# Low products among the high ones in the feature panels, four blocks behind

## The chip, the cores and the metric

The kernel runs on one core of one Trainium2 chip. The metric is the device time of one execution, in microseconds (us). The profile is one execution recorded by the hardware; its times are us from the start of its span unless marked ns.

## What is computed

Two transformer-like blocks over 256 tokens of 2048 features, all in fp32. The first has two attention layers (a banded and dilated mixture, then a neighbourhood attention), the second a mixer layer (pooling, a gated delta rule, a linear recurrence) and a convolutional feed-forward network (FFN) of three times the width. By far the most arithmetic lies in the products of activations with weight matrices:

```python
def _layer_ab(x, ln, w_in, sink, w_out):
    proj = _rmsnorm(x, ln) @ w_in          # 2048 x 6656
    ...
    return x + y @ w_out
def _layer_c(x, ln, w_in, rpb, w_out):
    proj = _rmsnorm(x, ln) @ w_in          # 2048 x 8192
    ...
    return x + y @ w_out
def conv_ffn(h, w_up, conv_w, w_down):
    up = h @ w_up                          # 2048 x 12288
    gate, val = jnp.split(up, 2, axis=-1)
    gate = causal_dwconv(gate, conv_w)
    return (jax.nn.gelu(gate) * val) @ w_down
```

## The kernel before

TensorE gets its operands in the type fp32r. Each weight w and each activation x is split into a high half, rounded to that type, and a low half, what is left, and a product is built of three: high with high, high weight with low activation, low weight with high activation. The high halves of weights are made by ScalarE (a copy into `w_hi`, L437), the low halves by VectorE (`raw` minus `w_hi` into `w_lo`, L910).

Weights come in panels of 512 columns, each in four chunks of 1024 x 256 weights (1 MB). A chunk goes through the same stations every time: SyncE loads it into `raw[:, c]` (four buffers, each free once its low half has been made), ScalarE copies it to `w_hi[:, c % 2]`, VectorE writes `w_lo[:, c % 2]`, TensorE multiplies. `w_hi` and `w_lo` have two buffers each; `split` waits on `w_used`, which TensorE raises at the end of each chunk, before a buffer is written again. Semaphores `hi_ready` and `lo_ready` count the halves that are made.

There are two kinds of panel. In a *token panel* and in `deproject` (L1738 to L1750), activations are the stationary operand and 512 weight columns stream: all products are 512 columns wide (L1659, L1660, L1664 and L1741, L1742, L1746). In a *feature panel* (`panel`), weights are stationary: 128 x 128 of them are loaded (the weight load, PEld), and activations stream. There the high weights meet `x[:, k, :, :]`, high and low activation side by side, 512 columns (L1686), and the low weights meet the high activation only, `x[:, k, 0, :]`, 256 columns (L1696). The result is in PSUM: `out(j)` is one bank of 512 columns; its second half collects what ScalarE and VectorE later add to the first.

`panel` goes through its four chunks `c`; `h = c // 2` is the output half, `r = c % 2` the half of the 2048 input features. In each chunk TensorE does 16 high products (j is which 128 output features, k which 128 input features), in the order q, j, k, and then 16 low products in the order j, k, after a wait on `lo_ready`. 57 panels of the kernel are of this kind, 228 chunks in all: 11 of 13 in the first attention layer, 12 of 16 in the second, 10 in the mixer layer and 24 in the FFN. Hooks put other work among these: `ready` waits for the activations of a quarter, `within` runs after eight high products, `amid` after sixteen, `between` at the end of a chunk.

Each engine's list is written out in order by the program; there is no scheduler. What TensorE waits for stands in its list ahead of all the products behind it.

Of the kernel before, what the change touches and what calls it, by code (L numbers as in the profile page):

```python
# [24 lines left out]
P = 128  # L25
S = 256
# [24 lines left out]
AT_OUT2 = AT_IN2 + N_IN2  # L51
AT_FFN = AT_OUT2 + N_OUT
IN2_GATES = 3584


OUT2_ORDER = (0, 3, 1, 2)
# [57 lines left out]
def program(nc, a):  # L114

    ctx = ExitStack()
    with ctx:
# [8 lines left out]
        act_x = sb("act_x", [P, NK, 2, S], FR)  # L126
        act_hi, act_lo = act_x[:, :, 0, :], act_x[:, :, 1, :]
        raw = sb("raw", [P, 4, QK, PANEL])
        w_hi = sb("w_hi", [P, 2, QK, PANEL], FR)
# [1516 lines left out]
        def _(pe):  # L1646
# [20 lines left out]
                    if between:  # L1667
                        between(c)

            def panel(gp, x, between=None, ready=None, within=None, amid=None, after_out=False, flip=0):  # L1670


                for c in range(4):
                    h, r = c // 2, c % 2
                    if r == 0 and after_out:
                        pe.wait_ge(evacuated, 2 * gp - 2 + 2 * h)
                    elif r == 0 and gp > 0:
                        pe.wait_ge(evacuated, 2 * gp - 1 + h)
                    out = lambda j: acc[:, h ^ flip, j * PANEL:(j + 1) * PANEL]
                    pe.wait_ge(hi_ready, 4 * gp + c + 1)  # L1680
                    for q in range(2):
                        if ready and h == 0:
                            ready(2 * r + q)
                        for j in range(2):
                            for k in range(4 * q, 4 * q + 4):
                                mm(out(j), wide(w_hi[:, c % 2])[:, k, j * P:(j + 1) * P],  # L1686
                                   x[:, 8 * r + k, :, :].rearrange("p a s -> p (a s)"),
                                   start=(r == 0 and k == 0), stop=False, skip_group_check=True)
                        if within and q == 0:
                            within(c)  # L1690
                    if amid:
                        amid(c)
                    pe.wait_ge(lo_ready, 4 * gp + c + 1)
                    for j in range(2):
                        for k in range(8):
                            ins = mm(out(j)[:, 0:S], wide(w_lo[:, c % 2])[:, k, j * P:(j + 1) * P],  # L1696
                                     x[:, 8 * r + k, 0, :], start=False, stop=(r == 1 and k == 7),
                                     skip_group_check=True)
                    ins.then_inc(w_used, 1)
                    if between:  # L1700
                        between(c)
# [111 lines left out]
            def first_of(k, gp0=0):  # L1813

                def ready(quarter):
                    pe.wait_ge(lo_act, 4 * k + quarter + 1)

                def within(c):
                    if k in (1, 3) and c == 0:
                        turn_summed(k, gp0, 3)  # L1820

                def amid(c):
                    if k == 2 and c == 0:
                        turn_summed(k, gp0, 3)
                    if k == 0 and c == 2:
                        turn_params()
                    if c == (3 if k == 0 else 2 if k == 2 else 1):
                        spread_scale(k)
                return {"ready": ready, "within": within, "amid": amid, "after_out": k > 0}
# [67 lines left out]

            def attention_layer(layer):
                if layer == 0:
                    panel(0, act_x, **first_of(0))  # L1900
                    for p in range(1, N_AB - 1):
                        hook = attend(0, AB_FIRST_HEAD[p]) if p in AB_FIRST_HEAD else None
                        if p == 2:
                            pe.wait_ge(params_ready, 1)
                        if p in AB_BY_TOKEN:
                            token_panel(p, flipped(p, AB_BY_TOKEN), hook)
                        else:
                            panel(p, act_x, hook, flip=flipped(p, AB_BY_TOKEN), after_out=p - 1 in AB_BY_TOKEN)
                    panel(N_AB - 1, act_x, finish(0))
                else:  # L1910
                    panel(AT_C, act_x, **first_of(1, AT_OUT_AB))
                    panel(AT_C + 1, act_x)
                    token_panel(AT_C + 2, 0)
                    for r in range(2):
                        for i, (_, _, head) in enumerate(C_SIX):
                            p = 6 * r + 3 + i
                            hook = None if head is None else attend(1, 8 * r + head)
                            if p in C_BY_TOKEN:
                                token_panel(AT_C + p, flipped(p, C_BY_TOKEN), hook)
                            else:  # L1920
                                panel(AT_C + p, act_x, hook, flip=flipped(p, C_BY_TOKEN),
                                      after_out=p - 1 in C_BY_TOKEN)
                    panel(AT_C + N_C - 1, act_x, finish(1))
# [317 lines left out]
```

## Time and profile before

| | |
|---|---|
| time, median of 3 runs | 2105.36 us (2105.15 to 2105.58) |
| span of the profiled execution | 2103.4 us, its own time beside 2105.36 |
| TensorE (PE) busy | 2087.7 us, 99% |
| weight loads (PEld) busy | 1812.4 us, 86% |
| VectorE (DVE) busy | 1319.0 us, 63% |
| ScalarE (ACT) busy | 963.3 us, 46% |
| GpSimd (POOL) busy | 135.8 us, 6% |
| data moved | 387.36 MB, 184 GB/s |

How to read it: the busy time of PE counts overlapping products once, from the start of one to its modelled end, so a product that lasts 389 ns may have a successor that starts 227 ns after it. The distance from start to start is called a slot below. PEld is the load of the next stationary operand; it overlaps the product before. The label after an arrow (`<-`) is what an idle time ended with.

### The profile page before, as it was taken

The page shows a single profiled execution, that of the slowest core. Times are in us where ns is not written, and L with a number is a line of the kernel's source. Part 1 is how long each engine was busy: PE and PEld are TensorE (multiplying, and loading weights), DVE is VectorE, ACT ScalarE, POOL GpSimd, SP SyncE. Part 2 cuts the span into 40 slices and gives each one's busy share as a digit, 9 for nine tenths or more (in the row PEclk, how much of TensorE's full clock was granted, in tenths as well). Part 3 has the DMA queues.
Part 4 walks back from the last instruction along what each step waited for, and adds up shares of the span by engine and source line. Part 5 has one row for each costly group of instructions (what it writes and reads, how often), then busy time and mean ns, then how long its engine had stood idle before and what let it go on. Part 6 is the DMA issues. An engine that isn't in the chain of part 4 may idle for free.

```text
span 2103.4 us, 28345 instructions
## 1 busy us (share of the span) xinstructions
PE 2087.7 (99%) x11399; PEld 1812.4 (86%) x11399; DVE 1319.0 (63%) x1390; ACT 963.3 (46%) x1005; POOL 135.8 (6%) x78
## 2 busy tenths in 40 slices
PE   9999999999999999999999999999999999999998
PEld 8888888888888888888888888888888888888887
DVE  5666566565556567567788655776447765467655
ACT  5444445444444446545667344355334343334443
POOL 0000000000011000020000400002100021000310
PEclk9999999999999999999999999999999999999999
DMA  9755555656655666545554046555555555656553
GB/s 315 238 183 174 188 170 186 196 181 186 188 183 180 188 180 232 196 158 180 162 184 156 21 154 204 183 189 191 193 190 193 186 188 192 200 181 199 181 200 121
DMA packets 318077, 387.36 MB, mean 184 GB/s; under 512 B 9402, under 2 KB 251531, under 8 KB 317707
## 3 DMA queue, kind: packets, MB, share of 16 engines
q1 hardware_dynamic: 309419, 373.93, 55.1%
q10 hardware_dynamic: 8544, 11.77, 1.6%
q8 instruction: 89, 1.46, 0.3%
q14 instruction: 25, 0.20, 0.0%
HBM read 383.58 MB, written 4.69 MB: 185 GB/s over the span
## 4 chain that ended last, share of the span: by engine, by line
PE 96%; DVE 2%; ACT 1%; DMA 1%; issue 0%; SPq 0%; DVEq 0%; ACTq 0%
PE acc L1686 39%; PE acc L1696 20%; PE acc L1746 8%; PE acc L1741 8%; PE acc L1742 8%; PE acc L1660 2%; PE acc L1659 2%; PE acc L1664 2%; PE aux L1846 1%; PE aux L1872 1%; PE aux L1857 1%; DMA raw<-in_w_in_ab 1%; PE aux L2062 1%; PE aux L2022 1%; PE aux L1774 1%; DVE w_lo L910 0%
## 5 line engine op out<-in xcount | busy, mean ns | idle before, releaser
L910 DVE TENSOR_TENSOR w_lo<-raw,w_hi 128x2048 fp32r<-128x2048 f32 x346 | 802.5, 2320 | 545.6 <-ACT w_hi L437 545.5
L437 ACT ACTIVATE w_hi<-raw 128x2048 fp32r<-128x2048 f32 x346 | 662.0, 1913 | 685.7 <-PE acc L1696 309.9
L1686 PE MATMUL acc<-act_x,w_hi 128*128 128x512 f32 x2112 | 512.9, 395 | 2.5 <-ACT w_hi L437 2.4
L1686 PEld LDWEIGHTS acc<-act_x,w_hi 128*128 128x128 f32 x2112 | 391.0, 189 | 80.9 <-ACT w_hi L437 2.3
L1686 PE MATMUL acc<-ff_x,w_hi 128*128 128x512 f32 x1536 | 366.6, 391 | 0.0
L1686 PEld LDWEIGHTS acc<-ff_x,w_hi 128*128 128x128 f32 x1536 | 282.4, 188 | 54.7
L1696 PEld LDWEIGHTS acc<-act_x,w_lo 128*128 128x128 f32 x2112 | 270.4, 191 | 10.8 <-DVE w_lo L910 0.9
L1696 PE MATMUL acc<-act_x,w_lo 128*128 128x256 f32 x2112 | 274.9, 283 | 0.1
L1696 PEld LDWEIGHTS acc<-ff_x,w_lo 128*128 128x128 f32 x1536 | 196.9, 191 | 7.5
L1696 PE MATMUL acc<-ff_x,w_lo 128*128 128x256 f32 x1536 | 199.4, 283 | 0.0
L1741 PE MATMUL acc<-w_hi,act_x 128*128 128x512 f32 x464 | 181.0, 390 | 0.8 <-DVE act_x L1391 0.8
L1742 PE MATMUL acc<-w_hi,act_x 128*128 128x512 f32 x464 | 180.6, 389 | 0.0
L1746 PE MATMUL acc<-w_lo,act_x 128*128 128x512 f32 x464 | 114.6, 389 | 0.0
L1741 PEld LDWEIGHTS acc<-w_hi,act_x 128*128 128x128 f32 x464 | 87.1, 188 | 19.2 <-DVE act_x L1391 1.2
L1746 PEld LDWEIGHTS acc<-w_lo,act_x 128*128 128x128 f32 x464 | 87.1, 188 | 18.1
L1742 PEld LDWEIGHTS acc<-w_hi,act_x 128*128 128x128 f32 x464 | 87.1, 188 | 17.9
L1741 PE MATMUL acc<-w_hi,ff_x 128*128 128x512 f32 x256 | 100.2, 391 | 0.0
L1742 PE MATMUL acc<-w_hi,ff_x 128*128 128x512 f32 x256 | 99.7, 389 | 0.0
L437 ACT ACTIVATE proj<-acc 128x512 f32<-128x512 f32 x67 | 39.9, 596 | 119.4 <-PE acc L1696 113.7
L1640 POOL CAST act_x<-ff_gate x12 | 38.2, 3186 | 758.4 <-DVE ff_gate L1433 758.4
L565 ACT ACTIVATE work<-work,small 128x256 f32<-128x256 f32 (+1 forms) x64 | 29.5, 462 | 104.6 <-DVE small L1071 55.1
L957 DVE TENSOR_TENSOR proj<-acc,proj 128x512 f32<-128x512 f32 x66 | 45.6, 690 | 49.1 <-ACT proj L437 49.0
(311 smaller groups left out, 1818.5 us busy)
## 6 DMA issues: line engine op xcount, KB each, us to landing
raw<-in_ffn_up SPq DMA_DIRECT2D x96, 1024.0 KB, 5.1
raw<-in_w_in_c SPq DMA_DIRECT2D x64, 1024.0 KB, 5.7
raw<-in_w_in_ab SPq DMA_DIRECT2D x52, 1024.0 KB, 5.1
raw<-in_ffn_down SPq DMA_DIRECT2D x48, 1024.0 KB, 5.0
raw<-in_w_in SPq DMA_DIRECT2D x40, 1024.0 KB, 5.2
raw<-in_w_out_ab SPq DMA_DIRECT2D x16, 1024.0 KB, 5.1
raw<-in_w_out_c SPq DMA_DIRECT2D x16, 1024.0 KB, 5.1
raw<-in_w_out SPq DMA_DIRECT2D x16, 1024.0 KB, 5.0
```

What stands on the lines that cost most here:

```text
L437: copy = lambda out, in_, **k: nc.scalar.activation(out, in_, ACT.Copy, **k)
L910: tt(w_lo[:, c % 2], raw[:, c], w_hi[:, c % 2].bitcast(F32), ALU.subtract).then_inc(lo_ready, 1)
L957: tt(out, halves(h ^ flip)[:, :, 0, :], out, ALU.add).then_inc(summed, 1)
L1640: copy(hi, y).then_inc(ff_val, 1)
L1659: mm(out(t), x(act_hi, k, t), w_hi[:, c % 2, k, :], start=(c == 0 and k == 0), stop=False)
L1660: mm(out(t), x(act_lo, k, t), w_hi[:, c % 2, k, :], start=False, stop=False)
L1664: ins = mm(out(t), x(act_hi, k, t), w_lo[:, c % 2, k, :], start=False, stop=(c == 3 and k == QK - 1))
L1686: mm(out(j), wide(w_hi[:, c % 2])[:, k, j * P:(j + 1) * P], x[:, 8 * r + k, :, :].rearrange("p a s -> p (a s)"), start=(r == 0 and k == 0) ...
L1696: ins = mm(out(j)[:, 0:S], wide(w_lo[:, c % 2])[:, k, j * P:(j + 1) * P], x[:, 8 * r + k, 0, :], start=False, stop=(r == 1 and k == 7), sk ...
L1741: mm(out(t), x(hi, k, t), w_hi[:, c % 2, k, :], start=(c == 0 and k == 0), stop=False)
L1742: mm(out(t), x(lo, k, t), w_hi[:, c % 2, k, :], start=False, stop=False)
L1746: ins = mm(out(t), x(hi, k, t), w_lo[:, c % 2, k, :], start=False, stop=(c == 3 and k == QK - 1))
```

## The change

`panel` gets an argument `lag`, 4 unless given. The 16 high and 16 low products of a chunk are put in the same order q, j, k, and the low product of block n - lag follows the high one of block n. The wait on `lo_ready` moves to just before the first low product, after five high ones. After the sixteenth high product (and `amid`) the last `lag` low ones follow. With `lag=16` the order is two phases as before, except that the low products go in the order q, j, k; the very first panel is called so. Each product, its operands and the two PSUM banks are the same.

```diff
+LAG = 4
...
-            def panel(gp, x, between=None, ready=None, within=None, amid=None, after_out=False, flip=0):
+            def panel(gp, x, between=None, ready=None, within=None, amid=None, after_out=False, flip=0, lag=LAG):
...
+                    blocks_of = [(j, 4 * q + k) for q in range(2) for j in range(2) for k in range(4)]
...
                     pe.wait_ge(hi_ready, 4 * gp + c + 1)
-                    for q in range(2):
-                        if ready and h == 0:
-                            ready(2 * r + q)
-                        for j in range(2):
-                            for k in range(4 * q, 4 * q + 4):
-                                mm(out(j), wide(w_hi[:, c % 2])[:, k, j * P:(j + 1) * P],
-                                   x[:, 8 * r + k, :, :].rearrange("p a s -> p (a s)"),
-                                   start=(r == 0 and k == 0), stop=False, skip_group_check=True)
-                        if within and q == 0:
-                            within(c)
+                    for n in range(16):
+                        if ready and h == 0 and n % 8 == 0:
+                            ready(2 * r + n // 8)
+                        high_block(n)
+                        if within and n == 7:
+                            within(c)
+                        if n == lag:
+                            pe.wait_ge(lo_ready, 4 * gp + c + 1)
+                        if n >= lag:
+                            low_block(n - lag)
                     if amid:
                         amid(c)
-                    pe.wait_ge(lo_ready, 4 * gp + c + 1)
-                    for j in range(2):
-                        for k in range(8):
-                            ins = mm(out(j)[:, 0:S], wide(w_lo[:, c % 2])[:, k, j * P:(j + 1) * P],
-                                     x[:, 8 * r + k, 0, :], start=False, stop=(r == 1 and k == 7),
-                                     skip_group_check=True)
+                    if lag == 16:
+                        pe.wait_ge(lo_ready, 4 * gp + c + 1)
+                    for n in range(16 - lag, 16):
+                        ins = low_block(n)
                     ins.then_inc(w_used, 1)
...
-                    panel(0, act_x, **first_of(0))
+                    panel(0, act_x, lag=16, **first_of(0))
```

## Rows read from the trace of the kernel before

**Rows 1.** The page, busy time of TensorE and its granted clock in 40 slices.
```profile
PE 2087.7 (99%) x11399; PEld 1812.4 (86%) x11399; DVE 1319.0 (63%) x1390; ACT 963.3 (46%) x1005; POOL 135.8 (6%) x78
...
PEclk9999999999999999999999999999999999999999
```
**Rows 2.** The page, chain that ended last, by line; then the waits of TensorE.
```profile
PE acc L1686 39%; PE acc L1696 20%; PE acc L1746 8%; PE acc L1741 8%; PE acc L1742 8%; PE acc L1660 2%; PE acc L1659 2%; PE acc L1664 2%; PE aux L1846 1%; PE aux L1872 1%; PE aux L1857 1%; DMA raw<-in_w_in_ab 1%; PE aux L2062 1%; PE aux L2022 1%; PE aux L1774 1%; DVE w_lo L910 0%
...
PE acc L1686 <- ACT w_hi L437: 2.4, 2, 2.1
```
**Rows 3.** The page, groups by line: busy us, mean ns of one, idle before.
```profile
L1686 PE MATMUL acc<-act_x,w_hi 128*128 128x512 f32 x2112 | 512.9, 395 | 2.5 <-ACT w_hi L437 2.4
```
**Rows 4.** Timeline of an FFN chunk: start us, length us, engine, line, operation, count.
```profile
1604.67 3.82 PE L1686 MATMUL acc<-ff_x,w_hi 128*128 128x512 f32 x16
...
1606.83 2.29 DVE L910 TENSOR_TENSOR w_lo<-raw,w_hi 128x2048 fp32r<-128x2048 f32 x1 [2.68 <-ACT w_hi L437]
...
1608.33 2.08 PE L1696 MATMUL acc<-ff_x,w_lo 128*128 128x256 f32 x16
...
1610.24 3.14 PE L1686 MATMUL acc<-ff_x,w_hi 128*128 128x512 f32 x13
```
**Rows 5.** Timeline of TensorE, all-wide products right behind a narrow run.
```profile
338.42 0.40 PE L1741 MATMUL acc<-w_hi,ff_x 128*128 128x512 f32 x1
...
339.58 0.39 PE L1742 MATMUL acc<-w_hi,ff_x 128*128 128x512 f32 x1
...
341.84 0.39 PE L1742 MATMUL acc<-w_hi,ff_x 128*128 128x512 f32 x1
```
**Rows 6.** Timeline of VectorE and TensorE around a standstill before wide products.
```profile
821.42 4.48 DVE L910 TENSOR_TENSOR w_lo<-raw,w_hi 128x2048 fp32r<-128x2048 f32 x2
...
823.75 2.12 PE L1746 MATMUL acc<-w_lo,ff_x 128*128 128x512 f32 x8 [0.83 <-DVE w_lo L910]
825.71 0.40 PE L1741 MATMUL acc<-w_hi,ff_x 128*128 128x512 f32 x1
...
826.18 0.39 PE L1741 MATMUL acc<-w_hi,ff_x 128*128 128x512 f32 x1
...
828.44 0.39 PE L1741 MATMUL acc<-w_hi,ff_x 128*128 128x512 f32 x1
```
**Rows 7.** Line L1696 at 1602.77 (first narrow product), then at 1603.5: ns min/median/max.
```profile
L1696 PE MATMUL acc<-ff_x,w_lo x1: 278/278/278, 1602.8 to 1602.8; 128*128 128x256 f32 x1
...
L1696 PE MATMUL acc<-ff_x,w_lo x3: 283/283/283, 1603.2 to 1603.5; 128*128 128x256 f32 x3
```
**Rows 8.** Timeline of VectorE and TensorE where w_lo comes latest within its chunk.
```profile
36.72 2.28 DVE L910 TENSOR_TENSOR w_lo<-raw,w_hi 128x2048 fp32r<-128x2048 f32 x1
...
36.86 3.96 PE L1686 MATMUL acc<-act_x,w_hi 128*128 128x512 f32 x16
...
911.43 2.29 DVE L910 TENSOR_TENSOR w_lo<-raw,w_hi 128x2048 fp32r<-128x2048 f32 x1 [1.16 <-ACT w_hi L437]
...
911.55 3.88 PE L1686 MATMUL acc<-act_x,w_hi 128*128 128x512 f32 x16 [0.25 <-ACT w_hi L437]
...
1047.85 3.82 PE L1686 MATMUL acc<-act_x,w_hi 128*128 128x512 f32 x16
...
1053.41 3.82 PE L1686 MATMUL acc<-act_x,w_hi 128*128 128x512 f32 x16
...
1054.01 2.28 DVE L910 TENSOR_TENSOR w_lo<-raw,w_hi 128x2048 fp32r<-128x2048 f32 x1
...
1057.88 2.28 DVE L910 TENSOR_TENSOR w_lo<-raw,w_hi 128x2048 fp32r<-128x2048 f32 x1
...
1058.98 3.82 PE L1686 MATMUL acc<-act_x,w_hi 128*128 128x512 f32 x16
...
1862.86 2.28 DVE L910 TENSOR_TENSOR w_lo<-raw,w_hi 128x2048 fp32r<-128x2048 f32 x1
...
1864.28 3.82 PE L1686 MATMUL acc<-ff_x,w_hi 128*128 128x512 f32 x16
```

More of the change, by code:

```diff
@@ new lines, in high_block, with low_block @@
+                    def high_block(n):
+                        j, k = blocks_of[n]
+                        mm(out(j), wide(w_hi[:, c % 2])[:, k, j * P:(j + 1) * P],
+                           x[:, 8 * r + k, :, :].rearrange("p a s -> p (a s)"),
+                           start=(r == 0 and k == 0), stop=False, skip_group_check=True)
+                    def low_block(n):
+                        j, k = blocks_of[n]
+                        return mm(out(j)[:, 0:S], wide(w_lo[:, c % 2])[:, k, j * P:(j + 1) * P],
+                                  x[:, 8 * r + k, 0, :], start=False, stop=(r == 1 and k == 7),
+                                  skip_group_check=True)
```

## The prediction

> **What bounds the kernel now.** The page comes first: TensorE is busy 2087.7 of 2103.4 us, with a granted clock in the highest tenth in every slice (the 2.4 GHz level) [rows 1]. The chain that ended last confirms it: 39% of it lies in L1686 (the high products, 512 columns, "wide" here), 20% in L1696 (the low ones, 256 columns, "narrow"), and nearly all the rest in other lines of TensorE [rows 2]. Waits of TensorE are the third view: the longest in total is 2.4 us [rows 2]. So almost nothing is to be had from a wait, and anything that TensorE newly waits for is paid in full. What remains is the slot of each product, from its start to the start of the next. The groups by line give the counts, 2112 wide ones over act_x [rows 3], 1536 over ff_x and as many narrow, in 228 chunks of 16 + 16. Busy times there overlap (mean 395 ns a wide one), so slots have to be taken from starts in the timeline.
>
> A chunk of the FFN [rows 4]: wide ones start at 1604.67 and narrow ones at 1608.33, the next chunk at 1610.24. That is 3.66 / 16 = 229 ns a wide slot, 1.91 / 16 = 119.4 ns a narrow one, 5.57 us a chunk. These means hide a pattern, for which I looked at single products:
> - In a settled run of wide products a slot is 227 ns: 339.58 to 341.84 is ten in 2.26 us [rows 5].
> - The five slots after a narrow run are 232 ns: 338.42 to 339.58 is 1.16 us [rows 5]. That is 5 x 5 = 26 ns (unrounded) that each chunk pays.
> - After TensorE stood still for a low half, it was slow for longer: eight wide slots from 823.75 to 825.71, 245 ns each (the first is some 335), while 826.18 to 828.44 is ten of 226 [rows 6]. So the excess of 5 ns isn't made by the operands or the width of a product. It is a condition that TensorE gets into and out of.
> - The first narrow product after wide ones lasts 278 ns, the later ones 283 [rows 7]. By the timeline the later slots are 120 ns, so the first is about 115; I take 114, a little of rounding included (estimate). The second is already at 119.
>
> A narrow product without the excess thus costs 114, a wide one 227, and a chunk without any excess would be 16 x 341 = 5.46 us against 5.57.
>
> **The change part by part.** It adds and removes no product, load, copy, transfer or semaphore. Each chunk keeps its wait for the high half and its wait for the low half. It moves 12 of 16 narrow products among the wide ones: W0 to W4, then N0 W5 N1 W6 ... N10 W15, then N11 to N15. Of 228 chunks 224 change; the four of the first panel keep the old order.
>
> *The slots.* I read the excess as a backlog: something behind each product (its load, its issue) can keep a pace slower than 120 ns but faster than 227, and while it is behind, each slot costs 5 to 6 ns. The pace can be estimated from [rows 4, 5]: 16 narrow slots of 120 and 5 wide of 232 are 3.08 us for 21 products, 147 ns each (estimate). A lone narrow slot of 114 then leaves 33 ns of backlog, and the wide slot behind it works off 227 - 147 = 80, so the excess lasts 0.4 of that slot and costs 2 ns. An interleaved pair is 114 + 229 = 343 ns. No row shows a narrow product between two wide ones, so this is bounded: from below by 114 + 227 = 341 (no excess), from above by 120 + 232 = 352 (both with the excess), the far end of [rows 4, 5]. I take 343 since the mean pace of a pair, 171 ns a product, lies on the settled side of the estimated 147.
> The tail N11 to N15 costs 114 + 119 + 3 x 120 = 593. Its backlog is about 5 x 27 = 135 ns, gone in 1.6 wide slots at 85 ns each, so W0 to W4 of the next chunk cost 5 x 227 + 10 = 1145.
> Before: 16 x 227 + 26 + 114 + 119 + 14 x 120 = 5571 ns, which is the 5.57 of [rows 4]. After: 1145 + 11 x 343 + 593 = 5511. Saved: 60 ns x 224 = 13.4 us.
>
> *The earlier wait for the low half.* N0 waits for w_lo after W4 instead of after W15, 11 slots or 2.5 us earlier. VectorE is in time in most chunks: in [rows 4] it starts w_lo at 1606.83, done at 1609.12, for a chunk that starts at 1610.24. N0 is wanted 5 x 232 = 1.16 us after W0. I compared every end of w_lo with that; four chunks are late [rows 8]:
> - the chunk at 36.86: w_lo done at 36.72 + 2.28 = 39.00, N0 wanted at 36.86 + 1.16 + 0.14 (this run of 16 is that much longer than the usual 3.82) = 38.16. With 0.05 us from the end of w_lo to the product (821.42 + 2.28 = 823.70 to 823.75 [rows 6]) that is 0.89 us;
> - 911.55: done 913.72, wanted 912.77 (0.06 us longer): 1.00 us;
> - 1047.85 and 1053.41: the second is the worse, done 54.01 + 2.28 = 56.29, wanted 54.57: 1.77 us for both together, as the first wait already delays the second chunk. What is next late, the chunk at 1058.98 (done 1060.16, wanted 1060.14), is covered by it.
> The sum is 3.7 us, plus four restarts of TensorE at 0.14 us (335 instead of 227 for one slot, and the excess in those behind it, [rows 6]) = 4.2 us. Behind the waiting load stand W5 and everything after it in TensorE's order; behind those ScalarE's next copy to w_hi, which waits for the end of the chunk. The next in line are 11 FFN chunks like one another: w_lo done at 1862.86 + 2.28 = 1865.14, N0 wanted at 1864.28 + 1.16 = 1865.44 [rows 8]. They have 0.3 us to spare, less 0.12 if TensorE becomes 60 ns a chunk faster. I cost them at nothing; without that cover it would be some 0.1 us x 11.
>
> *Edits at nothing.* The end of a chunk still signals w_used, so copies to w_hi, evacuations and the loads into raw keep their order; the w_hi copy that releases w_lo at 1606.83 [rows 4] is 3.4 us ahead of its chunk. The turns and the scale product inside first panels keep their place among the wide products.
>
> Sum: 2103.4 - 13.4 + 4.2 = 2094.2 us of span. The three runs have a median of 2105.36, 2.0 above the profiled span, so the time is 2096.2.
>
> The Trainium skill has another sum. Its page TensorE: Matmul & The Clock Gate, section Back-to-back issue gap, gives N / 2.4 + 2.5 ns for a product alone: 216 + 109 = 325 ns a pair in whatever order, so no gain; the rows have 227 and 120, and its sum cannot explain the excess of either. The same page, section LDWEIGHTS, has a load of 128 columns at 107 ns, about the time of a narrow product; that is the first rival.
>
> **The rivals.**
> 1. *The load fills the narrow slot, in any order.* The load of the next product starts just after the present one starts, so one load always has to fit into a narrow slot. Then what the first narrow product gains, the product behind it gives back: 120 + 227 = 347. For it: the second narrow slot is already 119. Against it: the load can't be behind after the standstill of [rows 6], and there the wide slots are slow too. The chunk is 1145 + 11 x 347 + 593 = 5555, 3.6 us saved in all, against 4.2 of waits: 2106.0.
> 2. *Slower: each narrow product brings the excess on at once, and one wide product doesn't end it.* It takes five wide ones to be rid of it [rows 5] and only one narrow one to get it. Then all pairs cost 352 and W0 to W4 keep their 26: 1161 + 3872 + 593 = 5626, +12.3 us, with the waits +16.5: 2121.9. It decides from 348.5 ns a pair on, where nothing is saved any more and the waits alone are left.
> 3. *Nothing is in excess in the new order:* 341 a pair, no slow start: 1135 + 3751 + 593 = 5479, -20.6 + 4.2: 2089.0. The fast end of the forecast.
> 4. *VectorE becomes the bound.* Its work stands in order, so each late w_lo would delay its evacuations too. Share busy 63% [rows 1] and 0.3 us to spare in the next chunks speak against it; +3 us at most on the forecast.
>
> **How the numbers follow.** Forecast (pairs below 345, cases 3 and 4 with it) 0.52; rival 1 (345 to 348.5) 0.24; rival 2 0.24. A difference below 0.2% (4.2 us) can't be told from none here. Faster than 2101.2 needs 37 ns a chunk, a pair under 345: 0.52. Slower than 2109.6 needs a pair over 348.5: 0.24. The rest, 0.24, is the same. The range goes down to case 3, 2089, and up past rival 1 into the mildest part of rival 2, 2112 (349.5 a pair); its full price is left out.
>
> **What would show it.** In the profile after: a chunk of 5.51 us from first wide product to first wide product; narrow products among wide ones lasting 278 ns, not 283, and wide ones 389 to 391, not 395; TensorE idle for w_lo in about four places, 3.7 us in sum, all in the places named. Pairs of 347 show rival 1; 350 and more, with 283 and 394, rival 2. The prediction is wrong if the pair is above 345, or if the waits for w_lo are over 10 us.

## The result, and the profile after

| | time, median | ratio to before |
|---|---|---|
| before | 2105.26 us (2105.11 to 2105.58) | |
| after | 2121.53 us (2119.79 to 2121.58) | 1.0076 (1.0064 to 1.0087) |

The change makes the kernel 16.3 us slower. The forecast was 2096.2 with a range up to 2112; the time is that of rival 2, 2121.9. The page of after, its busy times, its chain by line and its groups (L1685 is now the high product, L1691 the low one):

```profile
span 2119.7 us, 28345 instructions
...
PE 2099.6 (99%) x11399; PEld 1807.1 (85%) x11399; DVE 1319.2 (62%) x1390; ACT 963.4 (45%) x1005; POOL 135.5 (6%) x78
...
PE acc L1685 38%; PE acc L1691 20%; PE acc L1759 8%; PE acc L1754 7%; PE acc L1755 7%; PE acc L1660 2%; PE acc L1661 2%; PE acc L1665 2%; PE aux L1859 1%; PE aux L1885 1%; DVE w_lo L911 1%; PE aux L1870 1%; DMA raw<-in_w_in_ab 1%; PE aux L2075 1%; PE aux L2035 1%
...
L1685 PE MATMUL acc<-act_x,w_hi 128*128 128x512 f32 x2112 | 685.9, 399 | 4.4 <-ACT w_hi L438 2.5
L1691 PE MATMUL acc<-act_x,w_lo 128*128 128x256 f32 x2112 | 501.3, 281 | 2.8 <-DVE w_lo L911 2.7
```

The count of products is that of [rows 1] and the other engines are busy for as long as there. TensorE is busy for 11.9 us more, so most of the loss is neither a wait nor another engine. The mean high product lasts 399 ns against 395 [rows 3]. (The 685.9 against 512.9 us of busy time there says nothing: a low product now lies over each end of a high one, and no successor of the same line does.) The clock is not it: the granted clock is 0.999 in the mean of the profiled run, the 2.4 GHz level as in [rows 1].

A chunk of the FFN in the timeline of TensorE (start us, length us, engine, line, operation, count) shows where the time is:

```profile
1611.21 1.32 PE L1685 MATMUL acc<-ff_x,w_hi 128*128 128x512 f32 x5
1612.37 0.28 PE L1691 MATMUL acc<-ff_x,w_lo 128*128 128x256 f32 x1
1612.49 0.40 PE L1685 MATMUL acc<-ff_x,w_hi 128*128 128x512 f32 x1
...
1616.26 0.76 PE L1691 MATMUL acc<-ff_x,w_lo 128*128 128x256 f32 x5
1616.85 0.86 PE L1685 MATMUL acc<-ff_x,w_hi 128*128 128x512 f32 x3
```

The chunk lasts 1616.85 - 1611.21 = 5.64 us against 5.57 [rows 4]. Its first five wide slots are 1.16 us, as before [rows 5]; the 11 pairs take 1616.26 - 1612.37 = 3.89 us, 354 ns each. But not all chunks do this. Another one of the same trace:

```profile
1327.42 1.32 PE L1685 MATMUL acc<-ff_x,w_hi 128*128 128x512 f32 x5
1328.58 0.28 PE L1691 MATMUL acc<-ff_x,w_lo 128*128 128x256 f32 x1
...
1332.39 0.75 PE L1691 MATMUL acc<-ff_x,w_lo 128*128 128x256 f32 x5
1332.98 0.86 PE L1685 MATMUL acc<-ff_x,w_hi 128*128 128x512 f32 x3
```

Here 11 pairs take 3.81 us, 346.4 each, and the chunk 5.56 us, no more than before. Taking the starts of all products of both traces, I summed each of the 228 chunks of after and set it against the same chunk of before. There are two rhythms. In one, six slots repeat exactly: narrow 113, wide 233, narrow 117, wide 241, narrow 120, wide 236, together 1060 ns or 353.3 a pair. The other comes in two forms of the same mean: in 22 chunks four slots repeat, 117, 231, 112, 233, in 29 chunks the narrow slots are 116 or 117 and the wide ones 230; both are 346.5 to 346.8 a pair. Nearly every chunk keeps to one rhythm from its first pair to its last.

Which rhythm a chunk takes can be read from its fourth and fifth wide slot, right ahead of N0 (the first narrow product; W0 is the first wide one). Behind a narrow run the wide slots go 233, 236, 228, 232, 231, then 227. Where N0 comes behind 236, 228 or behind 228, 233 (each within 1 ns; a chunk whose slots start 230, 231, 236, 228, 233, for example), the pairs run at 347: 51 of 51 chunks. Behind any other two, mostly 232, 231 or 227s, none does (173 chunks). The same rule, formed on this trace, also parts the run in which the low products read `w_hi` (below): 50 and 174 chunks, no exception. So the rhythm hangs on how far TensorE is in its slow slots when the first narrow product comes; the reason for that is open.

| chunks | count | against before, us |
|---|---|---|
| rhythm of 353 ns a pair | 166 | +11.7 (70.6 ns each) |
| rhythm of 347 | 51 | -0.4 (-7.9 ns each) |
| N0 waits for `w_lo` | 4 | +3.9 |
| a wait for `act_x`, then one for `w_hi` | 1 | +1.4 |
| first panel, and two chunks with transposes (L1787) among their pairs | 6 | +0.1 |

That is 16.7; other lines give 0.4 back, and the difference of the spans is 16.3. Summed by product over the whole kernel, high slots grew from 842.5 to 865.6 us and low slots fell from 438.0 to 431.6.

The waits of TensorE for `w_lo` (in total, times, longest), and three of the four products that waited:

```profile
PE acc L1691 <- DVE w_lo L911: 2.7, 4, 0.9
...
39.15 0.39 PE L1691 MATMUL acc<-act_x,w_lo 128*128 128x256 f32 x1 [0.78 <-DVE w_lo L911]
...
1057.29 0.39 PE L1691 MATMUL acc<-act_x,w_lo 128*128 128x256 f32 x1 [0.56 <-DVE w_lo L911]
...
1063.69 0.38 PE L1691 MATMUL acc<-act_x,w_lo 128*128 128x256 f32 x1 [0.48 <-DVE w_lo L911]
```

The +1.4 is a wait that the prediction did not have. The products at L1787 (transposes, the `amid` hook) stand after the sixteenth high product. ScalarE and VectorE make `act_x` from them, and the ninth wide product of the next chunk needs it. Before (L1774 there), then after:

```profile
902.79 1.04 PE L1774 MATMUL aux<-ident,proj 128*128 128x128 f32 x8
903.58 2.15 PE L1696 MATMUL acc<-act_x,w_lo 128*128 128x256 f32 x16
903.87 1.57 ACT L437 ACTIVATE act_x<-aux,params 128x256 fp32r<-128x256 f32 x4 [2.53 <-PE aux L1774]
...
905.58 2.68 PE L1686 MATMUL acc<-act_x,w_hi 128*128 128x512 f32 x11
```
```profile
908.34 1.04 PE L1787 MATMUL aux<-ident,proj 128*128 128x128 f32 x8
...
909.13 0.72 PE L1691 MATMUL acc<-act_x,w_lo 128*128 128x256 f32 x4
909.42 1.57 ACT L438 ACTIVATE act_x<-aux,params 128x256 fp32r<-128x256 f32 x4 [4.04 <-PE aux L1787]
909.69 1.32 PE L1685 MATMUL acc<-act_x,w_hi 128*128 128x512 f32 x5
...
912.73 0.50 PE L1685 MATMUL acc<-act_x,w_hi 128*128 128x512 f32 x1 [0.54 <-DVE act_x L1038]
...
917.10 1.39 PE L1685 MATMUL acc<-act_x,w_hi 128*128 128x512 f32 x5 [0.80 <-ACT w_hi L438]
```

From the transposes to the next chunk it was 905.58 - 902.79 = 2.79 us, now it is 1.35: sixteen narrow products gave cover, four do so now. The ninth wide product stands 0.54 us for `act_x`, and ScalarE is so much later with the next `w_hi` that TensorE waits 0.80 us for it instead of 0.25 [rows 8].

### The profile page after: what moved, and what is told of

It reads as the page before. It is cut to its first block, busy times and chain, and to the rows that moved or that the text cites. A ratio compares the mean times of both kernels' runs of the same rounds, so it can differ in the third digit from the quotient of the medians.

```text
span 2119.7 us, 28345 instructions
## 1 busy us (share of the span) xinstructions
PE 2099.6 (99%) x11399; PEld 1807.1 (85%) x11399; DVE 1319.2 (62%) x1390; ACT 963.4 (45%) x1005; POOL 135.5 (6%) x78
## 4 chain that ended last, share of the span: by engine, by line
PE 94%; DVE 3%; ACT 1%; DMA 1%; issue 1%; SPq 0%; DVEq 0%; ACTq 0%
PE acc L1685 38%; PE acc L1691 20%; PE acc L1759 8%; PE acc L1754 7%; PE acc L1755 7%; PE acc L1660 2%; PE acc L1661 2%; PE acc L1665 2%; PE aux L1859 1%; PE aux L1885 1%; DVE w_lo L911 1%; PE aux L1870 1%; DMA raw<-in_w_in_ab 1%; PE aux L2075 1%; PE aux L2035 1%
## 5 line engine op out<-in xcount | busy, mean ns | idle before, releaser
L1685 PE MATMUL acc<-act_x,w_hi 128*128 128x512 f32 x2112 | 685.9, 399 | 4.4 <-ACT w_hi L438 2.5
L1691 PE MATMUL acc<-act_x,w_lo 128*128 128x256 f32 x2112 | 501.3, 281 | 2.8 <-DVE w_lo L911 2.7
L1685 PE MATMUL acc<-ff_x,w_hi 128*128 128x512 f32 x1536 | 499.2, 397 | 0.0
L1685 PEld LDWEIGHTS acc<-act_x,w_hi 128*128 128x128 f32 x2112 | 389.7, 188 | 89.0 <-ACT w_hi L438 1.9
L1691 PEld LDWEIGHTS acc<-act_x,w_lo 128*128 128x128 f32 x2112 | 367.6, 189 | 17.0 <-DVE w_lo L911 5.4
L1691 PE MATMUL acc<-ff_x,w_lo 128*128 128x256 f32 x1536 | 369.2, 281 | 0.0
L1685 PEld LDWEIGHTS acc<-ff_x,w_hi 128*128 128x128 f32 x1536 | 282.3, 188 | 61.2
L1691 PEld LDWEIGHTS acc<-ff_x,w_lo 128*128 128x128 f32 x1536 | 269.9, 189 | 9.1
```

Source lines behind the costliest of these rows:

```text
L1685: mm(out(j), wide(w_hi[:, c % 2])[:, k, j * P:(j + 1) * P], x[:, 8 * r + k, :, :].rearrange("p a s -> p (a s)"), start=(r == 0 and k == 0) ...
L1691: return mm(out(j)[:, 0:S], wide(w_lo[:, c % 2])[:, k, j * P:(j + 1) * P], x[:, 8 * r + k, 0, :], start=False, stop=(r == 1 and k == 7), s ...
```

## Experiments

All were run beside the kernel before, which took 2105.1 to 2105.2 us each time. Slots are medians over all chunks of a trace, from starts of single products. Runs without a ratio below were timed once. The first theory was that a slot is too short for the load of 128 stationary columns that lies in it, the second that it is a matter of the number of instructions in a time, the third that something else of the new order does it (the order q, j, k, the PSUM banks, the read of `w_lo`). A load lies in the slot of the product ahead of its own.

**The order alone, and half the pairs.**

```diff
-LAG = 4
+LAG = 16
```


> The changed kernel with lag 16 in all panels: two phases again, and of the change only the order q, j, k of the low products is left. Every theory: the order of low products among themselves costs nothing, 2105.3 us (within 1). Narrow slots 114, 119, 120 ..., wide ones 233, 236, 228, 232, 231, 227 ... as before. If it is nearer to 2121, the interleaving is not the cause and all theories fall.

2105.2 us, ratio 1.000 (0.9991 to 1.001). The new code with all low products behind the high ones costs nothing, so the order q, j, k of the low ones is acquitted.

```diff
-LAG = 4
+LAG = 8
```


> Lag 8 in place of 4: seven interleaved pairs a chunk in place of eleven, the low product now in the same PSUM bank as the high one before it, and the low half wanted four slots (0.9 us) later. If the cost is one of each interleaved pair: +69 ns a chunk x 7/11 = +44, x 224 = +9.8 us, and waits of under 1 us: 2115 to 2116. If the waits for the low half were the larger part: under 2110. If writing to alternate PSUM banks is what costs: 2106, with pairs of 347 or less.

2116.08 us, ratio 1.0052 (1.0035 to 1.0069), as expected for a price of each pair. The seven pairs of a chunk average 352 ns in 217 of the 228 chunks, which cost 42 ns a chunk more than in before. With lag 4 the products of a pair write different PSUM banks, with lag 8 the same one, and the cost of a pair stayed: changing the bank is not the cause.

**The read of w_lo.** The low products read `w_hi`, with the same wait for the low half.

```diff
-                        return mm(out(j)[:, 0:S], wide(w_lo[:, c % 2])[:, k, j * P:(j + 1) * P],
+                        return mm(out(j)[:, 0:S], wide(w_hi[:, c % 2])[:, k, j * P:(j + 1) * P],
```


> The changed kernel, but the low products take their stationary operand from the high half, which has long been made; the low-weight correction is left out (the high part is added twice). The wait for the low half is still in the list. Widths, loads and order are those of the change, so slots stay as they are. If that wait still stands (it does here), nothing changes: 2121.5; this run tells whether reading w_lo behind VectorE's writing of it has a part in the slots. Every theory: 2121.5 within 1; a theory that the reads of w_lo collide with anything: clearly less.

2120.67 us, ratio 1.0074 (1.0059 to 1.009): the same as after. So it is not TensorE reading `w_lo` behind VectorE's writing of it. VectorE still writes `w_lo` here, so its writing as such was not taken away.

**Smaller loads.** In the kernel after, the high products load 64 of 128 stationary columns (all but the first of each sum), so that half of the output features of these panels is left out:

```diff
+                        m = P if r == 0 and k == 0 else P // 2
-                        mm(out(j), wide(w_hi[:, c % 2])[:, k, j * P:(j + 1) * P],
+                        mm(out(j)[0:m], wide(w_hi[:, c % 2])[:, k, j * P:j * P + m],
```


> The changed kernel, but every high product of the feature panels (but the first of each accumulation) loads and multiplies 64 stationary columns in place of 128; so half of the outputs of these panels is left out. The products stream as many columns as before. Load theory (the load that falls into a narrow slot is late, and its lateness passes to the wide product behind): the load in a narrow slot is halved, so pairs fall from 352 to 341 and the time by 11 x 11 ns x 224 = 27 us, to 2094. Switch theory (each wide product behind a narrow one costs more, whatever is loaded) and pace theory (the excess hangs on the number of instructions in a time): pairs stay at 352, 2121.

2093.13 us. Timeline of TensorE:

```profile
1603.65 0.28 PE L1692 MATMUL acc<-ff_x,w_lo 128*128 128x256 f32 x1
1603.76 0.39 PE L1686 MATMUL acc<-ff_x,w_hi 128*64 128x512 f32 x1
...
1606.37 0.28 PE L1692 MATMUL acc<-ff_x,w_lo 128*128 128x256 f32 x1
```

Eight pairs in 2.72 us, 340 each: no excess is left in a pair, with every product and every streamed column in its place. The number of instructions is the same, so the second theory, which was also mine behind the forecast, is out. The edit halves the high products together with their loads. But the slot that lost its excess is the narrow one (113), whose own product still has 128 columns; what changed for it is the load that lies in it. (The kernel before with high loads of 64 was not run, so what the order alone is worth at these loads is known by slots only.) Now the low products alone load 64, in the order of after:

```diff
-                        return mm(out(j)[:, 0:S], wide(w_lo[:, c % 2])[:, k, j * P:(j + 1) * P],
+                        return mm(out(j)[0:P // 2, 0:S], wide(w_lo[:, c % 2])[:, k, j * P:j * P + P // 2],
```


> The changed kernel, but every low product loads and multiplies 64 stationary columns in place of 128; half of the low-weight correction is left out. Load theory: these loads fall into wide slots, where there is room, so interleaved pairs stay at 352; only the five narrow slots in a row at the end gain 5 ns each, 5 us in all: 2116 to 2121. Switch and pace theory: 2121 too. If pairs fall to 341 here and not in the run with halved high loads, a product is slowed by its own load and not by the next one's.

2105.25 us, 11 below what the load theory asked for. The narrow slot still holds the full load of the wide product, yet pairs went from 353 to 347 (117.5 + 229) in 206 chunks, and to 340 (112 + 228) in four. The first chunk here is one of the four:

```profile
1601.71 0.28 PE L1691 MATMUL acc<-ff_x,w_lo 128*64 128x256 f32 x1
...
1605.45 0.74 PE L1691 MATMUL acc<-ff_x,w_lo 128*64 128x256 f32 x5
1606.03 1.32 PE L1685 MATMUL acc<-ff_x,w_hi 128*128 128x512 f32 x5
1607.19 0.28 PE L1691 MATMUL acc<-ff_x,w_lo 128*64 128x256 f32 x1
...
1611.00 0.74 PE L1691 MATMUL acc<-ff_x,w_lo 128*64 128x256 f32 x5
```

Eleven pairs in 3.74 us, and in the next chunk in 3.81: one code, two rhythms. The same edit in the kernel before:

> The kernel before (two phases), but every low product loads and multiplies 64 stationary columns in place of 128; half of the low-weight correction is left out. Load theory, now: what falls into a narrow slot is late when it is 128 columns, and the lateness is carried on until slack in wide slots has worked it off. Here 15 of 16 narrow slots hold a load of 64 columns: they fall from 120 to 114, and the five wide slots behind the run (26 ns) lose their excess but for the one load of 128 in the last narrow slot: 84 to 110 ns a chunk, 19 to 25 us: 2080 to 2086. A theory in which the excess comes from the run of short products as such (switch, pace): 2105.

2084.64 us. Narrow slots are 113.4 ns from the third on (the first two 118 and 116), and the chunk goes from 5567 to 5474 ns:

```profile
1600.32 3.81 PE L1686 MATMUL acc<-ff_x,w_hi 128*128 128x512 f32 x16
1603.97 1.99 PE L1696 MATMUL acc<-ff_x,w_lo 128*64 128x256 f32 x16
```

The wide products after this clean run still take 233, 236, 229, 232, 231. Only its last slot holds a load of 128, and the whole 26 ns are there; so the excess is not a backlog that grows with the length of the run. Whether that one slot brings it on or the return to loads of 128 does isn't parted here. In the run with high loads of 64, where the last narrow slot holds 64 and the four ahead of it 128, 10 of the 26 ns are left (229, 226, 229, 231, 230). Between this kernel and the last one only the order differs (with the waits that it brings), and it is worth 20.6 us.

**No narrow products.** The low ones stream 512 columns, interleaved (they add the product of two low halves):

```diff
-                        return mm(out(j)[:, 0:S], wide(w_lo[:, c % 2])[:, k, j * P:(j + 1) * P],
-                                  x[:, 8 * r + k, 0, :],
...
+                        return mm(out(j), wide(w_lo[:, c % 2])[:, k, j * P:(j + 1) * P],
+                                  x[:, 8 * r + k, :, :].rearrange("p a s -> p (a s)"),
...
```


> The changed kernel, but the low products stream 512 columns as the high ones do (a further product of low weight and low activation is added to the second half of the bank). The order, weights, buffers and alternating PSUM banks are those of the change; no slot is narrow. Load theory: every load falls into a wide slot, so all slots are 227: 32 x 227 = 7264 ns a chunk against 5571, 1.69 us x 224 = 379 us more than before, 2484. A theory that the alternation of buffers or of PSUM banks costs: slots of 230 to 233, 2506 or more.

2489.73 us (expected 2484), every slot 227. Alternating between the two weight buffers costs nothing without a change of width.

**Groups.** After every G high products, G low ones (G = 2, then 4):

```diff
-                        if n >= lag:
-                            low_block(n - lag)
+                        if lag < 16 and n >= lag and n % G == G - 1:
+                            for m in range(n - lag - (G - 1), n - lag + 1):
+                                low_block(m)
```


> The changed kernel with two low products behind every second high one: six wide, two narrow, then two and two, six narrow at the end; five changes from narrow to wide inside a chunk in place of eleven. Load theory with carrying on: the two wide products behind each change cost 6 + 9 ns more, and the first two narrow ones 7 less: 8 x 5 = 40 ns a chunk, 9 us, with 1 us of waits 2115. A fixed price of each change (69 / 11 = 6.3 ns): 31 ns, 7 us, 2113. If it is under 2105, groups are what the interleaving should have had.

> Four low products behind every fourth high one: eight wide, four narrow, four, four, four, eight narrow; two changes from narrow to wide inside a chunk. Load theory with carrying on: the four wide products behind each change cost 6 + 9 + 1 + 5 = 21 ns more, the narrow ones 7 less: 28 ns a chunk, 6.3 us: 2111 to 2112. A fixed price of each change: 13 ns, 2.8 us, 2108.

G = 2: 2113.41 us, ratio 1.0039 (1.0025 to 1.0053). G = 4: 2117.55, ratio 1.0061 (1.0044 to 1.0078), beyond both expectations. The wait for `lo_ready` stays behind the fifth high product in both. In groups of four the wide slots are 233, 236, 228, 233: each narrow group renews the first four of the five slow slots, and three of its own four are slow (119, 120, 120). In groups of two the slots are 114, 119, 234, 236, then 116, 112, 233, 231, or 349 a narrow and a wide one in the mean; the chunk is 5580 ns, 13 more than in before. Over 224 chunks that is 2.9 of its 8.2 us. The rest goes with five chunks that wait, the same as in after (2.9 us for `w_lo`, 0.6 for `act_x`), and not 1 us as expected; so 2113 was met by a sum whose terms were both off. With G = 4 a chunk is 5600 ns: 33 more than in before where 28 were expected, 7.0 us, and 5.5 us go with the same five chunks.

**One longer low product at the end**, in the kernel before, to give the load of the next chunk's first wide product more room (it adds 32 columns of the low-by-low product, once a chunk):

```diff
+                            n = 288 if (j, k) == (1, 7) else S
```


> The kernel before (two phases), but the last of the 16 low products of a chunk streams 288 columns in place of 256 (32 columns more of low weight and low activation, added to the second half of the bank). Load theory: the load of the next chunk's first high product falls into this slot; at 0.443 ns a column the slot is 128 ns in place of 120, enough for a load of 128 columns. The 26 ns behind it go, 7.5 come: -18.5 ns x 228 = -4.2 us, 2101. A theory in which the run of narrow products as such leaves an excess: +1.7 us, 2107.

2105.4 us, ratio 1.0001 (0.9992 to 1.001). The excess behind the run fell from 26 to 12 ns (230, 232, 231), and the last slot took 134 instead of 120 ns: nothing gained. The load theory had 2101, the other 2107; neither came.

**Other widths of the low product.** 320 and 384 columns, each in the kernel before and after, then 448 in before (these too add columns of the low-by-low product).

```diff
-                            ins = mm(out(j)[:, 0:S], wide(w_lo[:, c % 2])[:, k, j * P:(j + 1) * P],
-                                     x[:, 8 * r + k, 0, :],
+                            ins = mm(out(j)[:, 0:n], wide(w_lo[:, c % 2])[:, k, j * P:(j + 1) * P],
+                                     x[:, 8 * r + k, :, :].rearrange("p a s -> p (a s)")[:, 0:n],
```


> The kernel before (two phases), all low products of the feature panels 320 columns wide in place of 256. Load theory: slots are set by their columns, 142 ns, and hide any load; no excess behind them: 16 x 227 + 16 x 142 = 5900 ns a chunk against 5571, x 228 = +75 us, 2180. Pace theory of the prediction (147 ns a product): slots of 147 with five slow wide ones behind them, 6010 ns, +100 us, 2205.

> The changed kernel with all low products of the feature panels 320 columns wide. Load theory: the load in the low slot has 142 ns and is never late, so an interleaved pair is 227 + 142 = 369 and the chunk the same 5900 ns as in two phases: +74 us and 3 to 4 us of waits for the low half, 2183. Switch theory: 6 to 12 ns more for each of eleven pairs, 15 to 29 us: 2198 to 2212.

> The kernel before (two phases), all low products of the feature panels 384 columns wide. A slot is 170 ns by its columns. Overlap theory (a load lasts 188 ns; what costs is how long it overlaps the next one: 75 ns at 256 columns, 41 at 320, 18 here; 21 was free with loads of 64): slots of 170, no excess in them or behind them, chunk 16 x 227 + 16 x 170 = 6350 ns, +776 x 228 = +177 us, 2282. Narrow-slot theory (every slot below 512 columns with a load of 128 costs 5 ns, and 26 behind the run): 2307.

> The changed kernel, all low products 384 columns wide. Overlap theory: an interleaved pair is 227 + 170 = 397, no excess: the same 2282, plus 3 to 4 us of waits for the low half, 2286. Narrow-slot theory: 12 ns more a pair as at 320 columns, about 2320.

> The kernel before (two phases), all low products 448 columns wide, 3.5 columns streamed for each loaded. By columns the slot is 198 ns and the chunk 6807 ns, 2387 us. If the bound lies between 3 and 3.5 to 1: 2387. If only 4 to 1 is free: slots of 203 and 26 ns behind the run, 2412.

2200.3, 2218.01, 2307.35, 2329.51 and 2404.44 us. At 320 columns the slots are the 147 ns of the pace theory, and the load theory's 142 and 2180 did not come; at 384 a pace of 147 would leave slots free, and they are not:

```profile
1601.04 2.96 PE L1697 MATMUL acc<-ff_x,w_lo 128*128 128x384 f32 x16
1603.84 3.83 PE L1686 MATMUL acc<-ff_x,w_hi 128*128 128x512 f32 x16
1607.51 0.33 PE L1697 MATMUL acc<-ff_x,w_lo 128*128 128x384 f32 x1
```

2.80 us for 16 is 175 ns, where 384 columns at the rate of a settled wide product (227 / 512 = 0.443 ns) are 170; and the wide products behind it take 3.67 us instead of 16 x 227 = 3.63. The price of a narrow slot as such (2307) is met to 1 us. A load is recorded to last 188 ns, though, so 384 columns don't give it room by that figure. 448 columns (198 ns) do, and still are not free:

```profile
1603.95 3.81 PE L1686 MATMUL acc<-ff_x,w_hi 128*128 128x512 f32 x16
1607.60 3.40 PE L1697 MATMUL acc<-ff_x,w_lo 128*128 128x448 f32 x16
1610.84 0.40 PE L1686 MATMUL acc<-ff_x,w_hi 128*128 128x512 f32 x1
```

3.24 us for 16 is 203 ns. That was the end of the first theory. Interleaving 320 and 384 columns cost 17.7 and 22.2 us over their own two phases, as it does with 256 (16.3), and both came out above every expectation (2212 and about 2320).

**Half as many low products, 512 wide** (every other k left out), and loads of 64 under 192 and 384 columns, in the kernel before:

```diff
-                        for k in range(8):
+                        for k in range(1, 8, 2):
```


> The kernel before (two phases), but eight low products of 512 columns in a chunk in place of sixteen of 256: the same number of columns streamed, half the loads; half of the low-weight correction is left out (and low by low added in the other half). Both theories of the load: all slots 227, no excess anywhere: 24 x 227 = 5440 ns a chunk against 5571, -131 ns x 228 = -30 us, 2075. If the time went by columns streamed alone: 2105.


```diff
+                            n, m = 192, P // 2
+                            ins = mm(out(j)[0:m, 0:n], wide(w_lo[:, c % 2])[:, k, j * P:j * P + m],
```


> The kernel before (two phases), the low products 192 columns wide with loads of 64 columns, three columns streamed for each loaded; most of the low-weight correction is left out. By columns the slot is 85 ns. Size theory (a load of 64 is free): slots of 85 all along, and against the run with 256 by 64 (2084.6) 16 x 28.4 x 228 = 103 us less, 1981. Ratio theory (free from 4 to 1 on): slots of some 90, as at 384 by 128, 1999.

> The kernel before (two phases), the low products 384 columns wide with loads of 64 columns, six columns streamed for each loaded; half of the low-weight correction is left out. Ratio theory (free from 4 to 1 on): slots of 170; only the last narrow slot, with a load of 128 in it, leaves an excess: chunk 3632 + 26 + 16 x 170 = 6378 ns, +807 x 228 = +184 us, 2289. Rhythm theory (only those two forms are free): slots of 174 to 175 as at 384 by 128, 2306.

2078.75 (ratio 0.9875, 0.9858 to 0.9891), 2003.13 and 2296.42 us. The first streams exactly the columns of before:

```profile
1601.75 3.79 PE L1686 MATMUL acc<-ff_x,w_hi 128*128 128x512 f32 x16
1605.37 1.98 PE L1697 MATMUL acc<-ff_x,w_lo 128*128 128x512 f32 x8
1607.19 0.39 PE L1686 MATMUL acc<-ff_x,w_hi 128*128 128x512 f32 x1
```

5.44 us a chunk against 5.57 [rows 4]: 0.13 us a chunk is what the low products cost by being narrow (and twice as many) beside loads of 128, before any interleaving. That there are more of them is not it: at 256 x 64 the same number ran at 113.4 ns each, half of 227.

All slots in one table, by what is streamed in them and how many stationary columns are loaded beside it. Those of 512 columns and of 256 x 64 are settled slots, the others means of a run of 16; within a run they vary (384 x 128 starts at 171 to 185 and settles at 173):

| streamed x loaded | seen in | slot, ns | at 0.443 ns a column | excess |
|---|---|---|---|---|
| 512 x 128 | before, settled; lows of 512 | 227 | 227 | 0 |
| 256 x 64 | before with low loads of 64; after with high loads of 64 | 113.4 | 113.4 | 0 |
| 192 x 64 | two phases | 88.5 | 85 | 3.5 |
| 384 x 64 | two phases | 173.5 | 170 | 3.5 |
| 256 x 128 | before | 119.4 | 113.4 | 6 |
| 320 x 128 | two phases | 147 | 142 | 5 |
| 384 x 128 | two phases | 175 | 170 | 5 |
| 512 x 64 | after with low loads of 64 | 229 | 227 | 2 |
| 448 x 128 | two phases | 203 | 198 | 5 |

In a run of its own form only a slot with four streamed columns to one loaded is free, and only when no excess comes in from the slots ahead. Fewer cost, and so does the one form with more that has a run of its own, 384 x 64. The row of 512 x 64 does not stand by itself: each of these slots is behind a narrow one that holds 128. With high loads of 64 both slots of a pair are four to one (the narrow one holds the 64 of the wide product, the wide one the 128 of the narrow), which fits. It is not the whole rule: with low loads of 64 neither slot of a pair is four to one, and yet four chunks ran at 340. The table is an observation of nine forms, and its rule was formed after the fact. The three runs made last (448 x 128, 192 x 64, 384 x 64) agree with it in that none is free. One of the two theories had the slot of each within 2 ns (203, 90, 174 to 175), but not the same theory each time, and the one that calls every ratio from 4 to 1 on free failed at 384 x 64 (170 expected). Two totals fell between the two written down for each, the third 4 us above the nearer. Why such a ratio should matter is open.

## Why the prediction was wrong

- *What bounds the kernel*: right. TensorE's slots set the time, and 11.3 of the 16.3 us come from slots alone.
- *The excess is a condition that TensorE gets into and out of*: right. It is what passes from a narrow run to the next five wide slots, also when the slots of the run itself are at 113.4.
- *The size of the excess in a pair*: here it failed. The step was "a lone narrow slot of 114 then leaves 33 ns of backlog, and the wide slot behind it works off 227 - 147 = 80", so 2 ns. The wide slot behind a lone narrow one has 3 to 14 ns of excess (230 to 241) and the narrow one up to 7, so a pair is 353 or 347 where the sum had 343. Of the 129 ns between the 5511 of the sum and the 5640 of a chunk in the slower rhythm, 111 are in its 11 pairs. The same step, that wide slots work the excess off at 80 to 85 ns each, gave W0 to W4 10 ns of excess; they kept their 26, some 15 ns more. The tail is 3 ns longer. The pace of 147 ns was a division of one stretch by its count, on which 13.4 us of gain rested, and no row showed a lone narrow product. With the same number of instructions a pair ran at 340, so the number of instructions in a time does not set it. The rows had a hint: the standstill of [rows 6] has no narrow product in it, and a backlog would have been worked off while TensorE stood; yet it brought on more excess than 16 narrow products do.
- *The bounds*: 341 to 352 a pair. The 353.3 of the worse rhythm lies above: its narrow slots are 117 in the mean, below the 120 of the bound, but its wide ones are 237 (up to 241) where [rows 5] has 232. A bound put together from two settled stretches did not hold for their mixture.
- *Rival 1, 347 a pair*: its price occurs in 51 of 224 chunks, its ground, that the load in the narrow slot sets the pair in any order, does not hold: with that load at 128 throughout, pairs ran at 340, 347 and 353 ns. That this load has a part is shown by the 340 with high loads of 64.
- *Rival 2*: right in its statement, each narrow product brings the excess on and one wide one doesn't end it. That its total (2121.9) is within 0.4 us is in part luck: it had 55 ns for each of 224 chunks, measured are 70.6 for 166, -7.9 for 51. W0 to W4 kept their 26 ns, as it said.
- *The waits for w_lo*: the mechanism and the places were right, 2.7 us in four instead of 3.7; with the slow slots behind them +3.9 against the 4.2 of the sum. The FFN chunks with 0.3 us to spare did not wait.
- *Edits at nothing*: "the turns and the scale product inside first panels keep their place among the wide products" was true and not enough. What stands behind them changed, four narrow products instead of sixteen, and that was their cover: +1.4 us in one chunk.
- *VectorE as the bound*: did not come; 62% busy.
- *The signs*: 278 and 389 to 391 ns for the forecast, 283 and 394 with pairs over 350 for rival 2. Measured medians are 281 and 395 to 396, and the pairs are over 350 in most chunks. The wide products and the pairs showed the failure at first sight; the 281 lies between the two signs.

On the first rival's rule, the Trainium skill (TensorE: Matmul & The Clock Gate, section LDWEIGHTS) has loads whose time goes by stationary columns, 107 ns for 128. The traces agree on the dependence on columns; the recorded durations are longer, 188 ns for 128 and 134 for 64. In the trace of after the loads overlap the products (PEld is busy 85% of the span beside PE at 99%). The step of the rival that a load which has room beside a product costs nothing is not borne out by either figure: with 448 columns in 203 ns the excess is still there.

The sum of the same page of the Trainium skill, section Back-to-back issue gap, gives an estimate of 325 ns a pair whatever the order. The measured pairs, 353, 347 and 340 with the same streamed columns, differ from it and from each other, and the nearest of them is 15 ns above it.

No kernel here that computes the whole result was faster than before: two phases 2105.2, the longer last product 2105.4, groups of two 2113.4, lag 8 2116.1.

## What to carry to other kernels

Keep products at 512 columns where loads are 128; the same streamed columns took 5.44 us a chunk with 24 wide products and 5.57 with 16 wide and 16 narrow ones. Where narrow products with loads of 128 must be, keep them in one run, and don't alternate them with wide ones: each change of width brought back slow slots, even in groups of four. And before an estimate of a reordering is made, look for a stretch that shows the very sequence to be made; where none does, bounds from runs of each kind are not bounds, and of each hook list what stood behind it as cover for other engines.

## What the hardware showed that was not expected

- The slots lock into rhythms that repeat to the nanosecond: 353.3, 346.5 to 346.8 or 340 ns a pair. The same instructions run in one or another of them (166 and 51 chunks of after; 206 and 4 with low loads of 64), and neighbours often agree: the nine chunks from 1321.9 to 1366.3 us are all in the faster one. In after the two wide slots ahead of the first narrow one tell which it will be, in all 224 chunks; what makes it so is open, and with low loads of 64 that rule doesn't hold.
- In runs of one form, free slots were seen at four streamed columns to one loaded and at no other ratio (2, 2.5, 3, 3.5 and 6 were seen, at 3.5 to 6 ns a slot).
- The excess is carried on in a fixed sequence, which is entered at different places: 233, 236, 228, 232, 231 ns behind a run of 256 columns (with loads of 128 or 64), only 236, 228, 233, 231 behind 448 columns, 233, 231 behind 384 x 64, and nine slow slots with the same end behind 384 x 128 (229, 233, 236, 224, 231, 236, 228, 232, 231). Behind a last product of 288 columns 12 ns are left, but not for free.
- None of this is in a wait or in the busy share: PE reads 99% before and after, and only starts of single products show it.
